# A decoder layer on 8 cores: selector matrices, relative bias and look-ahead mask made by GpSimd from bucket numbers

### What does this kernel compute?

```python
def t5_bucket(dist):
    dist = jnp.maximum(dist, 0)
    n_log = REL_BUCKETS - REL_MAX_EXACT
    large = REL_MAX_EXACT + (jnp.log(jnp.maximum(dist, 1).astype(jnp.float32) / REL_MAX_EXACT)
                             / math.log(REL_MAX_DIST / REL_MAX_EXACT) * n_log).astype(jnp.int32)
    large = jnp.minimum(large, REL_BUCKETS - 1)
    return jnp.where(dist < REL_MAX_EXACT, dist, large)
...
    bias_c = bias_tab[t5_bucket(dist_c)].transpose(2, 3, 0, 1)
    s_c = jnp.einsum('btghd,bngd->bghtn', qg, kc) + bias_c
    p_cmp = masked_softmax(s_c, dist_c >= 0)
...
        bias = bias_tab_g[g_i, t5_bucket(t_b[:, None] - tok)].transpose(0, 1, 4, 2, 3)
        s = jnp.einsum('bqghd,bgqkd->bghqk', q_b, kk) + bias
```

### What does the change do?

The two selector matrices `ident` and `groups_m` are no longer part of the packed constants: GpSimd makes them from `fold_m` and `own_m`. The one-hot matrix, the row of NEG and the mask are no longer loaded. Instead each core loads the bucket number of each of its (token, key) pairs, 32 for a key ahead of the token. TensorE spreads these numbers and the table over the partitions, VectorE takes both out of the bank, and GpSimd makes the mask and, bucket by bucket, the bias of the four steps. The row of the bias in HBM and its four windows are gone. `BUCKETS_HERE` is 24.

```diff
-PACKED = [("fold", (TOK,)), ("ident", (P,)), ("groups", (P,)), ("own", (GRP,)), ("mine", (CORES,)), ("rope_k", (2, TT, HALF)),
+PACKED = [("fold", (TOK,)), ("own", (GRP,)), ("mine", (CORES,)), ("rope_k", (2, TT, HALF)),
           ("rope_q", (2, TOK)), ("pe_t", (2, CMP_BLOCK)), ("w2", (2, 2, HD))]
...
+BUCKETS_HERE = int(bucket_of(np.arange(T)).max()) + 1
...
+    dist = toks[:, None] - np.arange(T)[None, :]
     return {
-        "c_hot": bucket_rows(core),
+        "c_bucket": np.where(dist >= 0, bucket_of(dist), BUCKETS).astype(np.float32),
         "c_mine": np.tile(np.eye(CORES, dtype=np.float32)[core], (P, 1)),
-        "c_ahead": ahead,
...
-        bias_loads = [(rel[0:BUCKETS, :], a["rel_bias"]), (rel[BUCKETS:BUCKETS + 1, :], a["c_neg"]), (hot[:, :], a["c_hot"])]
-        row_loads = [(ahead_own, a["c_ahead"]), (rms_row, a["kv_norm"])]
+        bias_loads = [(rel[:, :], a["rel_t"]), (bucket_own, a["c_bucket"])]
+        row_loads = [(rms_row, a["kv_norm"])]
...
             pe.wait_ge(bias_const, 16 * len(bias_loads))
-            pe.matmul(att[0][0:HEADS, 0:ROW], rel[:, :], hot[:, :], start=True, stop=True).then_inc(full["att0"], 1)
             pe.wait_ge(const_in, 16)
+            pe.wait_ge(selectors_ready, 1)
+            for s in range(STEPS):
+                for h in range(GRP):
+                    head = GRP * s + h
+                    pe.matmul(att[0][h * TOK:(h + 1) * TOK, s * BUCKETS:(s + 1) * BUCKETS],
+                              ident[0:HEADS, head:head + 1].to_broadcast([HEADS, TOK]), rel[:, :], start=True, stop=True)
+            pe.matmul(att[0][:, STEPS * BUCKETS:STEPS * BUCKETS + T], groups_m[0:TOK, :], bucket_own, start=True, stop=True
+                      ).then_inc(full["att0"], 1)
...
-            wait_empty("att0", "ahead")
-            pe.matmul(att[0][:, 0:T], groups_m[0:TOK, :], ahead_own, start=True, stop=True).then_inc(full["att0"], 1)
...
-            take("att0", "ahead", ahead[:, :], T)
...
-            take("att0", "bias", bias_row[:, :], ROW, HEADS)
+            take("att0", "bias", rel_bucket[:, :], STEPS * BUCKETS + T)
...
-            dve.wait_ge(bias_in, 16 * GRP)
+            dve.wait_ge(bias_ready, 1)
             nsa(0)
             turn_light("r0")
-            wait_taken(dve, "att0", "ahead")
+            dve.wait_ge(ahead_ready, 1)
...
+            chain = Chain(pool, pool_chain)
+            pool.wait_ge(const_in, 16)
+            grid = [P, GRP, TOK]
+            pool.tensor_copy(groups_m[:, :].rearrange("p (g t) -> p g t", g=GRP), bcast(fold_m[:, :], 1, grid))
+            pool.tensor_tensor(ident[:, :].rearrange("p (g t) -> p g t", g=GRP), bcast(fold_m[:, :], 1, grid),
+                               bcast(own_m[:, :], 2, grid), ALU.mult).then_inc(selectors_ready, 1)
 
             wait_taken(pool, "att0", "bias")
-            pool.dma_start(bias_rows, bias_row[:, :]).then_inc(bias_out, 16)
-            pool.wait_ge(bias_out, 16)
-            for h in range(GRP):
-                window = bass.AP(bias_rows.tensor, h * ROW, [[1, TOK], [GRP * ROW, STEPS], [1, T]])
-                pool.dma_start(bias[h * TOK:(h + 1) * TOK, :, :], window).then_inc(bias_in, 16)
+            pool.tensor_scalar(ahead[:, :], bucket, float(BUCKETS), NEG, ALU.is_equal, ALU.mult).then_inc(ahead_ready, 1)
+            for b in range(BUCKETS_HERE):
+                to = term if b else bias
+                for s in range(STEPS):
+                    ins = pool.tensor_scalar(to[:, s, :], bucket, float(b), rel_own[:, s * BUCKETS + b:s * BUCKETS + b + 1],
+                                             ALU.is_equal, ALU.mult)
+                if b:
+                    chain.link(ins)
+                    ins = pool.tensor_tensor(bias[:, :, :], bias[:, :, :], term[:, :, :], ALU.add)
+                chain.link(ins)
+            pool.wait_ge(ahead_ready, 1)
+            pool.tensor_tensor(bias[:, :, :], bias[:, :, :], bcast(ahead[:, :], 1, [P, STEPS, T]), ALU.add).then_inc(bias_ready, 1)
```

More of the change, by code:

```diff
@@ L51 @@
 MEM_SCALE = HD ** -0.5
-ROW = 288
 UNIT = 2048
@@ L112 @@
     "big1": ["cmp", "ks", "vs", "nsa0out", "nsa1out", "ckv", "nsa2out", "nsa3out"] + ["mk", "mv", "rep1", "rep3", "peer"],
-    "att0": ["bias", "ahead", "kc", "nsa0", "nsa1", "nsa2", "ct", "nsa3"]
+    "att0": ["bias", "kc", "nsa0", "nsa1", "nsa2", "ct", "nsa3"]
             + [f"mla{s}{w}" for s in range(STEPS) for w in ("q", "scores", "mix", "out")]
@@ L216, in view_of, with bucket_of @@
     return columns
-def bucket_rows(core):
-    dist = TOK * core + TOK - 1 - np.arange(ROW)
+def bucket_of(dist):
     d = np.maximum(dist, 0)
@@ L225, in bucket_rows @@
                          / np.float32(math.log(MAX_DIST / MAX_EXACT)) * np.float32(n_log)).astype(np.int32)
[L226 to L230, removed]
+    return np.where(d < MAX_EXACT, d, np.minimum(large, BUCKETS - 1))
+BUCKETS_HERE = int(bucket_of(np.arange(T)).max()) + 1
 def own_tokens(core):
@@ L245, in shared_constants @@
     return {
-        "c_ident": np.eye(P, dtype=np.float32),
         "c_fold": np.tile(eye, (GRP, 1)),
-        "c_groups": np.tile(eye, (GRP, GRP)),
         "c_own": np.repeat(np.eye(GRP, dtype=np.float32), TOK, 0),
         "c_spread": np.repeat(np.eye(GRP, dtype=np.float32), TOK, 1),
-        "c_neg": np.full((1, HEADS), NEG, np.float32),
         "c_rope_k": np.ascontiguousarray(rope_tables().reshape(2, TT, P, HALF).transpose(2, 0, 1, 3)),
@@ L258, in core_constants @@
     toks = own_tokens(core)
-    ahead = np.where(toks[:, None] >= np.arange(T)[None, :], 0.0, NEG).astype(np.float32)
+    dist = toks[:, None] - np.arange(T)[None, :]
     return {
-        "c_hot": bucket_rows(core),
+        "c_bucket": np.where(dist >= 0, bucket_of(dist), BUCKETS).astype(np.float32),
         "c_mine": np.tile(np.eye(CORES, dtype=np.float32)[core], (P, 1)),
-        "c_ahead": ahead,
         "c_rope_q": np.ascontiguousarray(np.tile(rope_tables()[:, toks].transpose(2, 0, 1), (GRP, 1, 1))),
@@ L326, in layer_kernel @@
             [("ffn_rows", [GRP, 2, 512], F32)])
-        bias_row = sb("bias_row", [HEADS, ROW])
-        hot = sb("hot", [BUCKETS + 1, ROW])
-        rel = sb("rel", [BUCKETS + 1, HEADS])
+        rel = sb("rel", [HEADS, BUCKETS])
+        rel_bucket = sb("rel_bucket", [P, STEPS * BUCKETS + T])
+        rel_own = rel_bucket[:, 0:STEPS * BUCKETS]
+        bucket = rel_bucket[:, STEPS * BUCKETS:STEPS * BUCKETS + T]
+        ident = sb("ident", [P, P])
+        groups_m = sb("groups_m", [P, P])
         mq_t = sb("mq_t", [P, MEM_HEADS, TOK])
@@ L333, in layer_kernel @@
         packed = sb("packed", [P, sum(math.prod(shape) for _, shape in PACKED)])
-        fold_m, ident, groups_m, own_m, mine, rope_k, rope_q, pe_t, w2 = (
+        fold_m, own_m, mine, rope_k, rope_q, pe_t, w2 = (
             view_of(packed[:, first:first + math.prod(shape)], shape) for first, shape in packed_places())
@@ L338, in layer_kernel @@
         rms_g = sb("rms_g", [P, KV_RANK])
-        rms_row, ahead_own = c_nat[0:1, 0, :], c_t[0:TOK, 0, :]
+        rms_row, bucket_own = c_t[0:1, 2:4, :].rearrange("p a t -> p (a t)"), c_t[0:TOK, 0, :]
+        term = c_nat[:, :, :].rearrange("p t (s k) -> p (t s) k", k=T)
         keys_t = sb("keys_t", [P, 2, N_KEYS])
@@ L376, in layer_kernel @@
         att = [bank["att0"], bank["att1"]]
-        bias_rows = nc.dram_tensor("bias_rows", (HEADS, ROW), F32, kind="Internal").ap()
         unit_in = [sem(f"unit_in{k}") for k in range(SLOTS)]
@@ L391, in layer_kernel @@
         row_in, spread_ready = sem("row_in"), sem("spread_ready")
-        bias_out, bias_in = sem("bias_out"), sem("bias_in")
+        selectors_ready, ahead_ready, bias_ready = sem("selectors_ready"), sem("ahead_ready"), sem("bias_ready")
         cleared = sem("cleared")
@@ L401, in layer_kernel @@
         summed, centred, normed, stored = sem("summed"), sem("centred"), sem("normed"), sem("stored")
-        act_chain, dve_chain = sem("act_chain"), sem("dve_chain")
+        act_chain, dve_chain, pool_chain = sem("act_chain"), sem("dve_chain"), sem("pool_chain")
         class Chain:
@@ L1490, in shared_arrays @@
         "stream": weight_stream(i), "x_all": rows_down(i["x"][0]), "mem_t": rows_down(i["mem"][0]),
-        "rel_bias": i["rel_bias"], "kv_norm": i["mla_kv_norm"][0].reshape(1, KV_RANK), "ln_t": ln,
+        "rel_t": i["rel_bias"].T, "kv_norm": i["mla_kv_norm"][0].reshape(1, KV_RANK), "ln_t": ln,
         "keys_t": i["peer_sub_keys"][0].transpose(2, 0, 1), "peer_uv": np.concatenate([i["peer_u"][0], i["peer_v"][0]], 1),
@@ L1494, in shared_arrays @@
     }
-    arrays |= {n: shared_constants()[n] for n in ("c_iota", "c_spread", "c_neg")}
+    arrays |= {n: shared_constants()[n] for n in ("c_iota", "c_spread")}
     return {n: np.ascontiguousarray(v) for n, v in arrays.items()}
@@ L1502, in core_arrays @@
     shared = shared_constants()
-    parts = {"fold": shared["c_fold"], "ident": shared["c_ident"], "groups": shared["c_groups"], "own": shared["c_own"],
```

(1 more changed line is left out.)

### What does the profiler show before the change?

One profiled execution on the slowest core, in us unless ns is written; L12 is line 12 of the kernel. 1 busy time (PEld: TensorE's weight loads), 2 busy tenths in 40 slices (PEclk: granted clock), 3 DMA queues, 4 the chain that ended last, 5 costly groups with the idle time before them and its releaser, 6 DMA issues.

```text
span 793.5 us, 7390 instructions; the slowest of 8 cores (790.6 to 793.5 us)
## 1 busy us (share of the span) xinstructions
PE 555.7 (70%) x3160; PEld 249.9 (31%) x3160; DVE 214.1 (27%) x509; ACT 66.3 (8%) x171; POOL 47.1 (6%) x47
## 2 busy tenths in 40 slices
PE   2999989997997866756799999397677233222323
PEld 2865763343332422222266422133332000000000
DVE  1301000012102211110200010043488953444435
ACT  0000000002002110100100000001022100000001
POOL 1010000000000000000000000000030221121400
PEclk9999998887887777977988887676695555555555
DMA  8999999999999999999999999999999999999994
GB/s 266 341 328 335 345 340 351 344 346 342 342 348 335 351 341 343 343 352 344 349 344 343 346 344 335 341 344 346 344 343 342 348 349 336 344 338 349 349 339 164
DMA packets 18127, 267.24 MB, mean 337 GB/s; under 512 B 2390, under 2 KB 2859, under 8 KB 3760
## 3 DMA queue, kind: packets, MB, share of 16 engines
q1 hardware_dynamic: 12544, 199.05, 72.7%
q0 software_dynamic: 5408, 67.65, 24.8%
q10 hardware_dynamic: 144, 0.08, 0.0%
HBM read 266.50 MB, written 0.28 MB: 336 GB/s over the span
## 4 chain that ended last, share of the span: by engine, by line
DMA 55%; PE 39%; DVE 3%; ACT 1%; issue 1%; SPq 0%; DVEq 0%; POOLq 0%
DMA t_ring<-stream 36%; DMA t_ring<-peer_uv,t_experts 15%; PE acc L559 11%; PE big L607 10%; PE big L594 7%; DMA t_ring<-peer_uv,t_last_halves 5%; PE big L751 2%; PE big L908 2%; PE fold L548 1%; DVE t_ring L1374 1%; PE att L642 1%; PE big L671 1%; ACT t_probs L944 1%; PE att L652 0%; PE acc L896 0%
## 5 line engine op out<-in xcount | busy, mean ns | idle before, releaser
L908 PE MATMUL big<-t_ring,t_diag 128*32 128x512 f32 x256 | 63.1, 1056 | 118.6 <-DVE t_diag L1380 113.3
L1374 DVE CUSTOM_DVE_ANT_0 t_ring<-t_ring,t_x_rep 128x2048 f32<-128x2048 f32 x32 | 73.3, 2291 | 73.0 <-DMA t_ring<-peer_uv,t_experts 72.6
L559 PE MATMUL acc<-t_ring,t_x_own 128*32 128x512 f32 x528 | 79.5, 708 | 19.2 <-DMA t_ring<-stream 19.0
L1076 DVE STREAM_TRANSPOSE t_partial<-acc 128x512 f32<-128x512 f32 (+1 forms) x37 | 25.9, 699 | 202.8 <-PE acc L559 169.9
L1439 POOL DMA_INDIRECT t_ring<-peer_uv,t_experts x30 | 33.9, 1129 | 654.8 <-DVE t_experts L1347 540.2
L908 PEld LDWEIGHTS big<-t_ring,t_diag 128*32 128x32 f32 x256 | 6.9, 140 | 175.2 <-DVE t_diag L1380 163.5
L594 PE MATMUL big<-t_x_all,t_ring 128*128 128x256 f32 x224 | 54.2, 403 | 0.9 <-DMA t_ring<-stream 0.9
L607 PE MATMUL big<-t_ring,t_x_all 128*128 128x512 f32 x96 | 52.1, 706 | 0.0
L594 PEld LDWEIGHTS big<-t_x_all,t_ring 128*128 128x128 f32 x224 | 44.9, 204 | 10.7 <-issue 3.1
L559 PE MATMUL acc<-t_ring,t_o_nsa 128*32 128x512 f32 x128 | 21.8, 773 | 24.7 <-DMA t_ring<-stream 24.7
L607 PE MATMUL big<-t_ring,t_mem_t 128*128 128x512 f32 x64 | 35.3, 709 | 1.5 <-issue 1.5
(11 more groups left out here) (246 smaller groups left out, 475.5 us busy)
## 6 DMA issues: line engine op xcount, KB each, us to landing
t_ring<-stream SPq DMA_DIRECT2D x43, 2048.0 KB, 34.1
t_ring<-stream SPq DMA_DIRECT2D x21, 4096.0 KB, 31.5
t_ring_mid<-stream SPq DMA_DIRECT2D x5, 1024.0 KB, 34.4
t_ring_flat<-stream SPq DMA_DIRECT2D x5, 1024.0 KB, 36.9
t_ring<-stream SPq DMA_DIRECT2D x4, 1024.0 KB, 23.4
t_x_all<-x_all SPq DMA_DIRECT2D x1, 2048.0 KB, 11.4
t_mem_t<-mem_t SPq DMA_DIRECT2D x1, 2048.0 KB, 27.1
t_ring<-stream SPq DMA_DIRECT2D x1, 896.0 KB, 14.4
```

The lines of the kernel that those rows point to most:

```text
L559: mm = pe.matmul(acc[lit(name) % 2][j * TOK:(j + 1) * TOK, :], tokens[:, GRP * m + j, :], w[:, j * 512:(j + 1) * 512], start=m == 0, stop= ...
L908: mm = pe.matmul(big[1][q * TOK:(q + 1) * TOK, :], diag[:, pair % 2, j, :], rows[:, q * 512:(q + 1) * 512], start=pair + j == 0, stop=pair ...
L1076: dve.transpose(partial[:, n % 2, 0:cols], acc[n % 2][:, 0:cols]).then_inc(acc_taken[n % 2], 1)
L1374: dve.tensor_tensor_reduce(rows, rows, x2_rep[:, :], 1.0, 0.0, ALU.mult, ALU.add, dots[:, pair, j:j + 1]).then_inc(dotted, 1)
```

### What were the times without the change?

| | |
|---|---|
| measured, median of 3 runs | 795.39 us (795.25 to 796.04) |
| profiled execution, slowest core | span 793.5 us (cores 790.6 to 793.5) |
| TensorE products busy | 555.7 us, 70% |
| VectorE busy | 214.1 us, 27% |
| GpSimd busy | 47.1 us, 6% |
| moved by DMA | 267.24 MB, mean 337 GB/s |
| chain that ended last | DMA 55%, PE 39%, DVE 3% |

### Faster or slower?

Change in run time: +2.5%.

| | median us | lowest to highest |
|---|---|---|
| before | 795.67 | 795.25 to 797.28 (5 runs) |
| changed | 815.99 | 815.38 to 817.19 (5 runs) |

The changed kernel is slower: the ratio of the times is 1.0252, with a 95% interval of 1.0238 to 1.0266, or 20.3 us.

What follows compares the result with a forecast made beforehand. Transfers were taken to bound the kernel, with GpSimd's bias ready in time: 795.4 us minus 2.1 us of removed transfers, with a little for the packets, gave 793.2 us, between 791.0 and 798.5 us.

Steps and rivals of the forecast that it cites:

- Transfers bound the kernel where the change acts: Every slice but first and last: DMA engines busy nine tenths or more at 328 to 352 GB/s, hiding the engines' work.
- What the change removes from the transfers is worth 2.1 us: DMA queues: bias windows, packed constants, c_hot and bias rows removed, about 0.71 MB, 2.1 us at 340 GB/s.
- the surcharge of up to 1 us: Bias windows: their 512 packets of 1 KB may cost more than their bytes, up to 1 us.
- The extra products of TensorE: TensorE near 31 us: 16 tiny products and one of 256 columns added, two removed; about a microsecond, costing nothing.
- A pass of GpSimd takes 4.2 us: Bias on GpSimd: four compare-and-multiplies at 0.5 us, an addition at 2.2 us; 101 us in all, ready at about 133 us.
- the slower outcome: Whole kernel: changed kernel slower than before, beyond the 0.2% band; chance 0.22.
- only a stop beyond some 34 us of transfers in flight costs: At the first bias read: TensorE's stop costs only what exceeds some 34 us of transfers in flight.
- Its slow case: GpSimd needs 8 us a pass, bias near 224 us, TensorE stands 47 us, kernel about 808 us; no separate chance.
- The rival that GpSimd's load itself slows the others: Experiments' rival: GpSimd's 175 us of running slows VectorE or lowers TensorE's clock, causing the 20 us; no chance given.

### Why was the prediction wrong?

**The main cause.** The bias comes too late. GpSimd needs 7.0 to 7.3 us for each of 24 passes and finishes at 206.6 us, while VectorE could read the bias at about 171 us on some cores and 181 us on others. TensorE then stands for 26 us on the slowest core, frees no slot, and the transfers, which bound the kernel, have holes from 205 to 295 us (232, 253 and 267 GB/s in three stretches of 30 us, where they ran at 339 to 347 GB/s before). With half of the passes left out the kernel took 793.6 us; with all of them, ordered so that each step of heads is finished before it is read, it took 793.9 us, against 816.0 us as changed. So neither the amount of GpSimd's work nor anything else in the change costs time, only when the bias is complete.

**Transfers bound the kernel where the change acts: right.** Before the change they ran at 328 to 352 GB/s in every slice but the first and last, and they do so again in the two kernels whose bias is in time.

**What the change removes from the transfers is worth 2.1 us: in agreement with what was measured.** The trace shows 0.70 MB less for the 0.71 MB forecast. With the bias in time the kernels took 793.6 and 793.9 us, ratios to before of 0.9976 [0.9964, 0.9988] and 0.9984 [0.9972, 0.9997]; the forecast of 793.2 us for 795.4 is 0.9972. The intervals are too wide to tell the surcharge of up to 1 us that was allowed for the small packets, and no run takes the transfers out alone. The extra products of TensorE, near 29 us, cost nothing that shows.

**A pass of GpSimd takes 4.2 us: the step that failed.** The addition on 128x1024 was put at 2.2 us and took 2.35. The compare-and-multiply on 128x256 was put at 0.5 us and took 1.14, 1.22 with the gap to the next: four of them are 4.9 us where 2.0 were counted. The estimate leaned on a clear (128x2048 in 1.8 us) and on an addition of VectorE, neither of which is this operation on this engine. A pass had an allowance of 6.0 us (24 of them between 31.5 us and the first read of the bias at 176.4 us); at 7.3 us it is over that, and at 4.2 us it would have been under. The forecast said itself that no row had the operation, and still gave the slower outcome a chance of only 0.22. The Trainium skill, page GPSIMD Engine Reference, section Performance versus the Vector engine, gives 4497 ns for an addition of two tensors of 2048 columns, 2.2 ns a column; the trace agrees, with 2.35 us for 1024 (2.3 ns). The section Engine selection of the same page of the Trainium skill calls operations with one input roughly line-rate. For the copy and the multiply-and-add measured here (0.40 and 0.41 us for 256 columns, 1.6 ns a column) that comes near, but for the compare-and-multiply it does not: 4.5 ns a column, and the measurement decides.

**If the bias is late, only a stop beyond some 34 us of transfers in flight costs: failed too, and by this step the dearer pass alone would have cost nothing.** With the measured 7.3 us the forecast's own terms give a bias at 207 us and a stop of 31 us, less than 34, and so no loss. Even at the longest wait of any core, 37 us, they give 3 us. (Its slow case, a pass of 8 us, adds up to 793.2 + 47 - 34 = 806 us, not the 808 us stated.) With 12, 22 and 28 passes in place of the 24 (the last four of the 28 add zeros) the loss could be set beside the lateness. Measured against the kernel with 12, the bias came 20.4, 34.7 and 64.0 us late with 22, 24 and 28 passes, and the median time, that of the slowest core, rose by 6.6, 22.4 and 51.5 us: 12 to 14 us were hidden there, and the rest was paid. The transfers in flight did run on for 32 us after TensorE stopped with 28 passes. But what they deliver in that time is also what carries the kernel over the stretch behind the stop. Before the change TensorE is busy for all of the 30 us from 205 to 235 us, and the transfers keep on at 339 GB/s. After a stop TensorE starts that stretch late and with the queue run down, frees slots no faster than it computes, and the transfers stall again: 23 GB/s in the 5 us from 235 us of the changed kernel, and 128 GB/s from 270 to 280 us with 28 passes, with TensorE busy throughout both. So in this kernel the queue's depth could not be subtracted in full from the stop, as a stretch bound by computation follows.

**How much is hidden goes with TensorE's clock behind the stop.** With 22 passes, in one profiled run, all cores read the bias at 192.3 to 193.5 us. The six with a granted clock of 0.97 to 1.00 from 205 to 235 us kept their transfers at 337 to 351 GB/s in that stretch and ended at 788.2 to 792.9 us, each at most 2.9 us later than the same core with half of the passes left out; the two with 0.78 fell to 313 and 331 GB/s there, to 285 and 279 GB/s in the next 30 us, and ended at 798.0 and 795.3 us. In the changed kernel all cores read the bias at 206.4 to 208.1 us; from 235 to 265 us the granted clock is 1.00 on cores 0 to 3 and 0.84 on cores 4 to 7, and the medians of the two dies are 806.2 and 812.0 us. With half of the passes left out, cores of unequal mean clock (0.744 to 0.796) ended within 3.3 us of each other. This compares cores that differ by themselves; no run changes the clock alone.

**The rival that GpSimd's load itself slows the others: not so.** With all the work in another order GpSimd was busy for 222 us, more than the 208 us of the changed kernel, and the time was 793.9 us. VectorE's busy time stayed at 214 to 215 us in all of them.

**Left open.** With 22 passes single runs lay between 794.9 and 806.3 us, where the changed kernel's five lie within 2 us. That fits a cost that comes or stays away with the clock of single cores, as above, but only one of the ten runs was seen in a trace. Why cores 4 to 7 have the lower clock in the changed kernel is open too.

### What carries over to other kernels?

Price work that is moved to an engine by a row of that engine with the same pair of operations; where the profile has none, the allowance it has (here 6.0 us for a pass) must be compared with a pessimistic estimate, not with the middle one. A late operand can cost more than its lateness minus what is in flight when a stretch bound by TensorE follows, and the more so on a core where TensorE's clock is low there. And before leaving work out, look at the order: the same work done step by step was in time.

### What did the runs show of the hardware that was not expected?

GpSimd, f32, one instruction, 256 columns of 128 partitions: copy 0.40 us; multiplication and addition with two constants 0.41 us; addition or multiplication of two tensors 0.72 us; compare alone or multiplication alone with a constant 0.85 us; compare and multiplication 1.12 to 1.14 us, with two constants or with a column of a tile as the factor (2.01 us for 512 columns). One arithmetic step costs twice what the pair of multiplication and addition does, so a multiplication by a constant with an addition of zero behind it should be the cheaper form; that was not tried.
